# Stick-breaking attention: pairs of heads by twos, queries and keys in groups of 256 columns, output by chunks of rows

### What is the reference?

```python
def stick_breaking_attention(h, w_in, w_out):
    b, s, _ = h.shape
    q, k, v = jnp.split(h @ w_in, 3, axis=-1)
    ...
    scale = HEAD_DIM ** -0.5
    outs = []
    for blk in range(s // BLOCK):
        t0 = blk * BLOCK
        kv_len = t0 + BLOCK
        ...
        z = jnp.einsum('bhtd,bhsd->bhts', qb, kb).astype(jnp.float32) * scale
        causal = (np.arange(kv_len)[None, :] < (t0 + np.arange(BLOCK))[:, None])
        log_beta = jax.nn.log_sigmoid(z)
        log_keep = jnp.where(causal, log_beta - z, 0.0)
        later = lax.cumsum(log_keep, axis=3, reverse=True) - log_keep
        weights = jnp.where(causal, jnp.exp(log_beta + later), 0.0)
        outs.append(jnp.einsum('bhts,bhsd->bhtd', weights.astype(vb.dtype), vb))
    o = jnp.concatenate(outs, axis=2).transpose(0, 2, 1, 3).reshape(b, s, SB_HEADS * HEAD_DIM)
    return o @ w_out
```

### What was edited?

Queries and keys come in eight groups of 256 columns (one tile each) in the order of `SB_GROUPS`. The list of steps is written anew: two pairs of heads at a time, Abs and Exp of both, then Ln of both. In the product with the values, the values are the stationary operand, so that the output comes out turned in PSUM (bank 3 or 2 for six pairs, the pair's own banks for the last two) and is split into its high and low part from there; the transposes go. Weights of the output come in tiles of two chunks of rows, and the output product goes chunk by chunk. Splits of weight tiles come in halves. The matmul that makes the row of norms (row sums) stands behind the first half of the first key group, that is, of the second tile; before, it stood near the end of the second tile.

```diff
+SB_GROUPS = [("q", 0), ("k", 0), ("v", 0), ("q", 1), ("k", 1), ("q", 2), ("k", 2), ("q", 3), ("k", 3), ("v", 1)]
...
         def stick_order():
-            back = []
-            for p in range(9):
-                back += [("break", p), ("value", p - 1)]
-            return beside(project_steps("sb") + OUT_STEPS, back,
-                          [9, 10, 11, 13, 14, 15, 16, 17, 21, 23, 24, 26, 27, 29, 29, 29, 30, 31])
+            front = [[step] for step in project_steps("sb")]
+            front += [[("out", c, n) for c in two] for n in range(2) for two in ((0, 1), (2, 3))]
+            front += [[("out", c, n) for n in range(2)] for c in range(4, KC)]
+            after = {}
...
+            for at, n, half_ in ((24, 14, 0), (25, 14, 1), (27, 15, 0), (28, 15, 1), (28, 16, 0), (29, 16, 1), (30, 17, 0)):
+                put(at, "split", n, half_)
+            places = {"value": (10, 11, 17, 18, 24, 24, 28, 29), "mixed": (10, 12, 18, 19, 25, 25, 28, 29),
+                      "abs": (5, 5, 13, 13, 19, 19, 24, 25), "ln": (6, 6, 14, 14, 20, 20, 25, 25),
+                      "keep": (6, 7, 14, 15, 20, 21, 25, 26), "later": (8, 9, 15, 16, 21, 22, 26, 27),
+                      "weigh": (9, 10, 16, 17, 22, 23, 27, 28), "cap": (9, 10, 16, 17, 22, 23, 27, 28),
+                      "score": (4, 4, 12, 12, 18, 18, 23, 24)}
+            for kind in ("mixed", "abs", "ln", "keep", "later", "weigh", "cap", "score", "value"):
+                for p, at in enumerate(places[kind]):
+                    if (kind, p) not in (("mixed", 6), ("mixed", 7)):
+                        put(at, kind, p)
+            put(28, "mixed", 6)
+            put(29, "mixed", 7)
+            return [step for at, f in enumerate(front) for step in f + after.get(at, [])]
...
         def stick_memory(p):
-            m = (arena[:, 0:1536], arena[:, 1536:3072], arena[:, 3072:4608])[p % 3]
-            return [m[:, 768 * k:768 * k + 768].rearrange("p (h s) -> p h s", h=2) for k in range(2)]
+            return [arena[:, a:a + 768].rearrange("p (h s) -> p h s", h=2) for a in (768 * (p % 4), 3072 + 768 * (p % 2))]
+
+        def stick_sums(p):
+            if p < 6:
+                return ps[:, 2 if p == 5 else 3, 0:S].rearrange("p (t s) -> p t s", t=NT)
+            return ps[:, 4 + 2 * (p % 2):6 + 2 * (p % 2), 384:512]
...
-                        if turned_ and g == FIRST_TURNED[m] and i_ == 0:
+                        if m != "sb" and turned_ and g == FIRST_TURNED[m] and i_ == 0:
                             row_sums(t_)
+                if m == "sb" and (g, half_) == (1, 0):
+                    row_sums(t_)
...
             def stick_values(p):
...
-                for k in range(2):
-                    v = slice(2048 + HD * (2 * p + k), 2048 + HD * (2 * p + k) + HD)
-                    o = [ps[:, b0 + k, 384 + HD * t:384 + HD * t + HD] for t in range(NT)]
-                    e.matmul(o[0], a[:, k, 0:P], proj[:, 0, v], start=True, stop=True)
-                    e.matmul(o[1], a[:, k, P:S], proj[:, 0, v], start=True, stop=False)
-                    last = e.matmul(o[1], a[:, k, S:384], proj[:, 1, v], start=False, stop=True)
+                for t, c, at in ((0, 0, 0), (1, 0, P), (1, 1, S)):
+                    for k in range(2):
+                        v = proj[:, c, 2048 + HD * (2 * p + k):2048 + HD * (2 * p + k) + HD]
+                        last = e.matmul(o[HD * k:HD * k + HD, t], v, a[:, k, at:at + P], start=c == 0, stop=c == t)
...
+            def out_chunk(m, c, halves_):
+                tile_, k = o_tiles[m][c // 2], c % 2
+                hi, lo = weights(w_hi, tile_), weights(w_lo, tile_)
+                m_hi, m_lo, ready = mix_at(m, c)
+                wait_split(tile_, k)
+                w.wait_ge(*ready)
+                for n in halves_:
+                    for t in range(NT):
...
+                        last = passes(ps[:, b, :], m_hi[:, P * t:P * t + P], m_lo[:, P * t:P * t + P],
+                                      hi[:, k, 512 * n:512 * n + 512], lo[:, k, 512 * n:512 * n + 512], c == 0, c == 7)
...
+                            if (n, t) == (1, 0):
+                                to, early = NEXT[m]
+                                for q in range(early):
+                                    turn(T[to], q)
```

More of the change, by code:

```diff
@@ L148, in wide @@
     return view(a, [[1, n], [0, width]])
[L151 to L158, removed]
 class Turned:
@@ L279, in out_tiles, with chunk_tiles @@
                     for half in halves_ for n0 in (0, 512)]
+        def chunk_tiles(w):
+            return [tile(2, 1024, [(0, 2, 0, 1024, rows(w, 2 * c, 2, 0, 1024))]) for c in range(KC // 2)]
         def ffn_tiles(gate, up, down):
@@ L299, in program @@
             if l == 0:
-                in_tiles["sb"] = [column_tiles(i["sb_w_in_2"][0], part * 1024 + half * 512, 512)
-                                  for half in range(2) for part in range(3)]
-                o_tiles["sb"] = out_tiles(i["sb_w_out_2"][0], OUT_SECOND)
+                in_tiles["sb"] = [column_tiles(i["sb_w_in_2"][0], *{"q": (256 * n, 256), "k": (1024 + 256 * n, 256),
+                                                                   "v": (2048 + 512 * n, 512)}[part]) for part, n in SB_GROUPS]
+                o_tiles["sb"] = chunk_tiles(i["sb_w_out_2"][0])
             else:
                 in_tiles["sw"] = [column_tiles(i["sw_w_in_2"][0], n0, n) for n0, n in SW_GROUPS]
-                o_tiles["sw"] = [tile(2, 1024, [(0, 2, 0, 1024, rows(i["sw_w_out_2"][0], 2 * c, 2, 0, 1024))]) for c in range(4)]
+                o_tiles["sw"] = chunk_tiles(i["sw_w_out_2"][0])
             ff_tiles.append(ffn_tiles(gu2[l, 1, :, 0:FF], gu2[l, 1, :, FF:2 * FF], dn2[l, 1]))
@@ L331, in program @@
              "f5": Turned("hf5", x, x_ready("sw"), [4, 5, 6, 7], gains_at=G_NORM2 + 5 * KC, cols=cols)}
-        mixT = Turned("mixsb", mix, lambda c: [(mixed, ("sb", c))], list(range(8)))
         def mix_at(m, c):
[L338 to L343, removed]
+            early = {0: (6, 7, 0, 1), 1: (6, 7, 0, 1), "sb": (0, 1, 2, 3), "sw": ()}[m]
+            ready = lo_turned, ("mix", m, 2 if m in (0, 1) and c == 3 else c)
+            if c in early:
+                k = early.index(c)
+                return ffT[:, k, 0:S], ffT[:, k, S:2 * S], ready
+            return hT_hi[:, c], hT_lo[:, c], ready
         NEXT = {0: ("f0", 2), 1: ("f1", 2), "sb": ("f3", 4), "sw": ("f5", 4),
@@ L422, in project_steps @@
             return [("project", g, n, half_) for g, tiles in enumerate(in_tiles[m]) for n in range(len(tiles)) for half_ in range(2)]
-        OUT_STEPS = [("mix_turn",)] + [("out_start", n, h) for n in range(2) for h in range(2)] + [("out_end", 0), ("out_end", 1)]
         def first_order(l):
@@ L490, in evacuated @@
         def evacuated(m, g, t):
-            turned_ = (m in (0, 1) and len(IN_GROUPS[g]) > 2) or (m == "sb" and g % 3 < 2)
+            turned_ = (m in (0, 1) and len(IN_GROUPS[g]) > 2) or (m == "sb" and SB_GROUPS[g][0] != "v")
             if m == "sw":
@@ L500, in columns_of @@
             if m == "sb":
[L501 to L504, removed]
+                part, n = SB_GROUPS[g]
+                if part == "v":
+                    return 2048 + 512 * n, 512, None, None
+                return None, 256, 2 * n + (8 if part == "k" else 0), (1.0 if part == "k" else HD ** -0.5,)
             if m == "sw":
@@ L883, in out_products @@
                             bank_free[b] = (added, (m, n, t))
[L885 to L898, removed]
             def out_rest(m):
-                last_chunks = (OUT_FIRST if m in (0, 1) else OUT_SECOND)[1]
-                out_products(m, 0, 1, (2, 3), last_chunks, o_tiles[m][2], False, True)
-                out_products(m, 1, 1, (2,), last_chunks, o_tiles[m][3], False, True)
+                out_products(m, 0, 1, (2, 3), OUT_FIRST[1], o_tiles[m][2], False, True)
+                out_products(m, 1, 1, (2,), OUT_FIRST[1], o_tiles[m][3], False, True)
                 to, early = NEXT[m]
@@ L906, in out_rest @@
                     turn(T[to], q)
-                out_products(m, 1, 1, (3,), last_chunks, o_tiles[m][3], False, True)
+                out_products(m, 1, 1, (3,), OUT_FIRST[1], o_tiles[m][3], False, True)
+            def out_chunk(m, c, halves_):
[6 more added lines that the diff above has]
+                    for t in range(NT):
+                        b = 2 * n + t
+                        if c == 0:
+                            wait_bank(b)
+                        last = passes(ps[:, b, :], m_hi[:, P * t:P * t + P], m_lo[:, P * t:P * t + P],
+                                      hi[:, k, 512 * n:512 * n + 512], lo[:, k, 512 * n:512 * n + 512], c == 0, c == 7)
+                        if (n, t) == (1, 1):
+                            if c % 2:
+                                last.then_inc(*used.inc(tile_))
+                        elif c == 7:
+                            last.then_inc(*product.inc((m, "out", n, t)))
```

(160 more changed lines are left out.)

3 lines of the change are left out of this document (2 added, 1 removed).

### What did one profiled run look like?

The page is one execution under the profiler, slowest core; times in us unless marked ns, Lnnn a source line. Parts: engine busy times, 40 slices in busy tenths (PEclk is TensorE's granted clock), DMA queues, the critical chain, the costliest instruction groups (busy, mean ns, idle before and its releaser), DMA issues.

```text
span 1660.7 us, 25771 instructions
## 1 busy us (share of the span) xinstructions
PE 1613.6 (97%) x11125; PEld 1469.3 (88%) x11125; DVE 938.0 (56%) x1166; ACT 776.7 (47%) x985; POOL 139.4 (8%) x174
## 2 busy tenths in 40 slices
PE   7999999999999998999999889999999998899999
PEld 6989999988899997999998779999999997589998
DVE  4866455567565555555464545455654557665544
ACT  4555433366453444433447554443533436553442
POOL 1240000122300000100000000000000002510000
PEclk9999999999999999999999999999999999999999
DMA  7534655643355554555553316555555553255552
GB/s 276 148 122 153 190 191 178 203 150 106 126 192 176 192 190 152 165 191 178 185 172 126 127 51 203 181 190 187 178 178 179 188 183 111 77 167 188 183 190 85
DMA packets 202652, 274.33 MB, mean 165 GB/s; under 512 B 14005, under 2 KB 164619, under 8 KB 202539
## 3 DMA queue, kind: packets, MB, share of 16 engines
q1 hardware_dynamic: 202398, 272.64, 50.9%
q10 hardware_dynamic: 140, 0.04, 0.0%
HBM read 271.53 MB, written 1.13 MB: 164 GB/s over the span
## 4 chain that ended last, share of the span: by engine, by line
PE 90%; DVE 5%; ACT 3%; DMA 1%; issue 1%; POOL 0%; ACTq 0%; SPq 0%; DVEq 0%
PE ps L636 28%; PE ps L637 27%; PE ps L638 27%; DVE w_lo L1533 2%; PE ps L819 1%; PE ps L829 1%; DVE work L2055 1%; PE ps L849 1%; PE ps L1001 1%; DVE hT_lo L1542 1%; DVE x L1645 1%; ACT work L1448 1%; ACT w_hi L1173 0%; DMA work<-in_t_table 0%; PE ps L843 0%
## 5 line engine op out<-in xcount | busy, mean ns | idle before, releaser
L1533 DVE TENSOR_TENSOR w_lo<-raw,w_hi 128x2048 fp32r<-128x2048 f32 (+1 forms) x219 | 500.5, 2286 | 441.1 <-ACT w_hi L1181 440.2
L636 PE MATMUL ps<-hT_hi,w_hi 128*128 128x256 f32 x2432 | 694.3, 285 | 0.4 <-DVE hT_lo L1542 0.4
L637 PE MATMUL ps<-hT_lo,w_hi 128*128 128x256 f32 x2432 | 688.5, 283 | 0.0
L638 PE MATMUL ps<-hT_hi,w_lo 128*128 128x256 f32 x2432 | 688.4, 283 | 0.0
L1181 ACT ACTIVATE w_hi<-raw 128x2048 fp32r<-128x2048 f32 (+1 forms) x219 | 417.9, 1909 | 414.6 <-PE ps L638 414.6
L636 PEld LDWEIGHTS ps<-hT_hi,w_hi 128*128 128x128 f32 x2432 | 466.3, 192 | 5.2 <-issue 1.5
L637 PEld LDWEIGHTS ps<-hT_lo,w_hi 128*128 128x128 f32 x2432 | 466.4, 192 | 3.3 <-issue 0.5
L638 PEld LDWEIGHTS ps<-hT_hi,w_lo 128*128 128x128 f32 x2432 | 466.3, 192 | 0.0
L636 PE MATMUL ps<-w_hi,ffT 128*128 128x512 f32 x560 | 222.3, 397 | 0.0
L637 PE MATMUL ps<-w_lo,ffT 128*128 128x512 f32 x560 | 221.2, 395 | 0.0
L638 PE MATMUL ps<-w_hi,ffT 128*128 128x512 f32 x560 | 221.1, 395 | 0.0
(11 more groups left out here) (199 smaller groups left out, 1315.7 us busy)
## 6 DMA issues: line engine op xcount, KB each, us to landing
raw<-in_ffn_w_gate_up SPq DMA_DIRECT2D x176, 512.0 KB, 4.8
raw<-in_ffn_w_down SPq DMA_DIRECT2D x44, 1024.0 KB, 4.9
raw<-in_w_gate SPq DMA_DIRECT2D x44, 512.0 KB, 4.0
raw<-in_w_up SPq DMA_DIRECT2D x44, 512.0 KB, 5.0
raw<-in_w_down SPq DMA_DIRECT2D x22, 1024.0 KB, 4.9
raw<-in_w_in SPq DMA_DIRECT2D x18, 1024.0 KB, 6.0
raw<-in_sb_w_in SPq DMA_DIRECT2D x12, 1024.0 KB, 5.2
raw<-in_w_o SPq DMA_DIRECT2D x16, 512.0 KB, 4.4
```

What stands on the lines that cost most here:

```text
L636: e.matmul(o, a_hi, b_hi, start=start, stop=False)
L637: e.matmul(o, a_hi, b_lo, start=False, stop=False)
L638: return e.matmul(o, a_lo, b_hi, start=False, stop=stop)
L1533: e.tensor_tensor(lo, r, hi.bitcast(F32), ALU.subtract).then_inc(*lo_split.inc(n))
```

### How long did it take before?

| | before |
|---|---|
| median of 3 runs | 1664.02 us (1663.73 to 1665.09) |
| the profiled execution's own time | 1662.49 us |
| its span in the profile | 1660.7 us |
| PE busy | 1613.6 us (97%) |
| DVE busy | 938.0 us (56%) |
| ACT busy | 776.7 us (47%) |
| chain that ended last, share of PE | 90% |
| mean granted PE clock | 0.992 of full speed |

### What was expected?

The prediction took TensorE to bound the kernel and this stage. It summed 7.5 us (idle) + 2 (transposes) + 3 (clock) − 2 (costs) = 10.5 us off 1664.0, giving 1653.5 us, range 1648 to 1660.

### What happened to the run time?

The edit saved 1.2% of the run time.

The kernel after the change takes 1644.30 us (median; 1644.08 to 1644.47) against 1664.55 us before in the same comparison: ratio 0.9879, 95% interval 0.9865 to 0.9892, or 20.3 us less. The profiled execution has a span of 1642.4 us, 18.3 us shorter than before. Its stage happened to begin 2.0 us later, behind a short piece of half clock near the start of the kernel that has nothing to do with the change. What comes behind the stage takes 669.1 and 669.2 us. So the difference that the change makes lies in the stage.

What follows compares the result with a forecast made beforehand.

Steps and rivals of the forecast that it cites:

- 7.5 of the 9.8 us go: In the stage's last 60 us TensorE stands idle 9.8 us; 7.5 us of that was expected to go.
- Why TensorE was idle: Late queries and keys of pairs 4 to 7, each pair alone through its chain, output product without other work; 8.0 us waits.
- Clock, 3 us: TensorE's lowered clock in the stage's last 60 us: most of the loss goes, 5 us at most, taken as 3.
- Transposes, 2 us: 16 transposes of the outputs taken out: some 4.5 us as recorded, perhaps 2 us of real time as records overlap.
- The change keeps the matmuls: On TensorE, matmuls of the projections, the scores and the output product stay; no gain was counted for them.
- Costs at the start and for the next stage's turns, 2 us: Estimated loss of 2 us: first group wants turned chunks and row sums earlier; next stage's turns stand closer behind last additions.
- Table loads, 10 us less on ScalarE: Table loads on ScalarE halve: 8 x 1.283 = 10 us less there, not counted in the sum.

### Why was the prediction right in its direction and half the size?

The forecast was 10.5 us less, 1653.5 us in a range of 1648 to 1660; 20.3 us less was measured, 1644.3 us, faster than the range allowed.

The main cause of the outcome is the new order of the pairs. Before, TensorE stood idle for 12.0 us of the stage and did 8.0 us of its work at half clock. 8.0 of the 12.0 us were waits for short copies of output chunks, the longest two of them because the chain of the next pair (Abs, Exp, table load, Ln, clamp, mask) stood ahead of these copies in the lists of ScalarE and VectorE; the rest were mostly waits for a pair's own mask, cap or copy. Now pairs go by twos with other matmuls laid between the links of the chain, 2.1 us of idle time are left and no half clock. Idle time and clock are thus some 13 of the 20.3 us. Two runs show that order does a good part of this. In the old kernel, moving only the first four turned output chunks ahead of the next pair gave 6.6 us. In the new kernel, putting the last four pairs back to one at a time cost 8.3 us, in which 4 more table loads are counted. That the order makes the other 5 to 7 us is read from the traces and was not run.

The forecast fell 9.8 us short, by two steps above all: it gave the new form of the product with the values no price (4.5 us by the trace), and it put the idle time that goes at 7.5 us where 11.5 us went (4.0 us). The clock, the transposes and the cost at the start make most of the rest.

- *Idle time, "7.5 of the 9.8 us go": the term that was mis-sized.* Right in kind, too small. Behind the start of the stage, idle time fell from 11.7 to 0.3 us. The forecast read only the last 60 us of the stage, where 9.8 us stood, and left out 1.9 us at the first pairs; and it kept 2.3 us in hand that did not stay.
- *Why TensorE was idle.* The forecast said that queries and keys of the late pairs come late, and that the output product has nothing else to do. Neither holds for the longest wait, 5.1 us: in the old kernel, with queries and keys as late as ever, issuing the first four turned output chunks ahead of the next pair removed it. Work was ready; its copies stood in the queues behind the wrong neighbour. In the new kernel queries and keys of pairs 4 and 5 do come earlier, 60.5 us behind the start of the stage and not 76.9, but those of pairs 6 and 7 come at 78.8 us, no earlier than before, and TensorE does not stand idle for them.
- *Clock, 3 us.* The matmuls of 512 columns took 3.8 us less, some 3.3 of it the clock (7.1 us of them at half clock, at 0.43 us from matmul to matmul where 0.23 is usual), and of what the transposes took some 0.4 us was the clock too. It went with the idle time, as said.
- *Transposes, 2 us.* It was 2.7 us, part of them at half clock.
- *"The change keeps the matmuls": the step that failed.* The forecast listed the products that stay and put the product with the values, whose operands change places, at nothing without a reason. It fell from 10.8 to 6.3 us, 4.5 us that stood nowhere in the sum. With the old form of this product put back alone the kernel took 1647.0 us, 2.7 us more (its four runs lie from 1645.05 to 1649.55), and in its trace the product itself took 4.4 us more.
- *Costs at the start and for the next stage's turns, 2 us.* It was 1.6 us, all at the start: 1.7 us of waiting for a turned input chunk and 0.2 us for the row of norms where 0.3 us had been. What lies behind the stage kept its length, 669.1 and 669.2 us.
- *Table loads, 10 us less on ScalarE.* They were rightly left out of the sum as a term of TensorE, but they are not free. With 8 loads added, a small Exp between the two Ln of each two pairs, the kernel took 1648.1 us (3.8 us more); with Ln moved ahead of a weight split and no load added, 1648.7 us (4.4 more); with both, 1659.4 us (15.1 more). Going by twos through ScalarE, with the weight split between Exp and Ln, is thus a condition of the gain: without it three quarters of the 20 us are lost again. The page "ScalarE: Activation LUTs" of the Trainium skill gives 1283 ns for a table load (What ACT_TABLE_LOAD costs); the trace agrees, 1283 ns. The same place adds some 1380 ns of drain to every switch; in the trace Ln starts 1.30 us behind the start of its load, and Exp ends where the load begins, so the trace shows no such second piece, and the measurement counts here.

The sum by measured terms: −11.5 (idle) + 1.6 (start) − 4.5 (values) − 3.8 (matmuls of 512 columns, most of it the clock) − 2.7 (transposes) + 0.5 (rest) = −20.4 us, the stage's difference but for rounding.

What stays open: how much of the order's gain belongs to the groups of 256 columns and to the output by chunks of rows, and what the transposes' going is worth by itself. None of these was run alone.

### What carries over to other kernels?

When engines walk fixed lists, look at each wait of the bound engine for what stood *ahead* of the awaited instruction on the engine that made it. A short copy behind a long chain can cost most of the chain (5.1 us here), and moving it may be one number. Count idle time over the whole stage and add what the lower clock costs beside the longer waits. And when operands of a matmul change places, price it anew, by the step from record to record: the same number of records can take little more than half the time.

### What did the runs show of the hardware that was not expected?

Two matmuls with 64 stationary columns each, writing to different halves of the partitions, ran side by side: in the trace after, the records of the value product start in twos (962.130 and 962.137, then 962.239 and 962.246), 0.11 us from two to two; over all 96 records, with the slower start of each group, that is 66 ns each. In the old form, 128 stationary columns and 64 moving, one record followed the other every 112 ns, although each moved half as many columns. In the kernel after, a matmul of the sums over later keys, with 128 stationary columns and 128 moving, also takes 0.11 us to the next, so with the full width fewer moving columns bought nothing. The weight loads got shorter too, from 190 to 192 ns down to 136 ns on average; how much of the gain is theirs, and how much comes from running two at once, no run separates. The page "TensorE: Matmul & The Clock Gate" of the Trainium skill says in Part 3 (Packing small matmuls) that matmuls in different tiles of the array run concurrently, and draws tiles in different row groups with starts some 4 ns apart; the trace agrees in kind, with column halves and 7 ns.

The granted clock fell to its lower level (0.50, that is 1.2 GHz) for 3.4 or 6.8 us beside waits of TensorE: at 945.7 behind the wait of 5.1 us in the old kernel, at 969.6 there behind waits of 0.8 and 0.5 us and ahead of the one of 2.3 us, and at 934.5 behind one of 1.8 us in the run that moved Ln ahead of a weight split. In the run that added 8 table loads, with three waits of 0.9 to 1.0 us, it did not fall in the stage, nor did it beside the wait of 1.7 us at the start of the stage in the kernel after. What decides it these runs do not show.
